# Attention of 64 sample rows against a cache: keys in two sides on the partitions' halves, maps combined on VectorE, rows transposed

## What was changed

Each head's cached scores are made with the first 512 keys on the upper 64 partitions and the last 512 on the lower 64, a column group for each map: four products of 64 x 64 weights. The own scores stand on the upper half only. Maxima and sums of the two sides are exchanged between the halves with small copies. VectorE subtracts the second map from the first, scaled, over 576 columns; TensorE transposes the result; the division by the first map's sum moves to the eviction. GpSimd stages the own keys in a block-diagonal buffer (kd) instead of the queries (qd).

```diff
@@ pool_stage_s
-                    nc.gpsimd.tensor_copy(qd[h % 2][64 * m:64 * m + 64, 64 * m:64 * m + 64],
-                                          qT[1][64 * m:64 * m + 64, h, 2 * P:NT[1]]).then_inc(z_qs, 1)
+                    nc.gpsimd.tensor_copy(kd[h % 2][64 * m:64 * m + 64, m, :],
+                                          kT[64 * m:64 * m + 64, h, SEQ:T]).then_inc(z_ks, 1)
@@ pe_sample
+        SIDES = (slice(0, DEC), slice(DEC, P))
+        OLD = PAST // 2
+        OWN = slice(P, 2 * P)
...
-                for c in range(2):
-                    mm = nc.tensor.matmul(misc[:, c, :], qd[b][:, :], kTc[b][:, c * 512:(c + 1) * 512],
-                                          start=True, stop=True)
+                for m in range(2):
+                    for side in range(2):
+                        mm = nc.tensor.matmul(misc[SIDES[side], m, :], qT[1][SIDES[m], h, 2 * P:NT[1]],
+                                              kTc[b][SIDES[m], side * OLD:(side + 1) * OLD], start=True, stop=True,
+                                              skip_group_check=True)
...
-                nc.tensor.matmul(misc[:, 3, 0:DEC], qd[b][:, :], kT[:, h, SEQ:T], start=True, stop=True,
-                                 skip_group_check=True).then_inc(z_own, 1)
+                nc.tensor.matmul(misc[0:DEC, 3, OWN], qT[1][:, h, 2 * P:NT[1]], kd[b][:].rearrange("p m n -> p (m n)"),
+                                 start=True, stop=True, skip_group_check=True).then_inc(z_own, 1)
...
-                for kt in range(PAST // P):
-                    nc.tensor.matmul(misc[:, 2, kt * DEC:(kt + 1) * DEC], exS[b][:, kt * P:(kt + 1) * P], dw[b][:, :],
-                                     start=True, stop=True, skip_group_check=True)
-                nc.tensor.matmul(misc[:, 3, DEC:2 * DEC], exS[b][:, PAST:PAST + P], dw[b][:, :],
-                                 start=True, stop=True, skip_group_check=True).then_inc(z_pt, 1)
+                for kt in range(OLD // P):
+                    nc.tensor.transpose(misc[:, 2, kt * P:(kt + 1) * P], exS[b][:, 0, kt * P:(kt + 1) * P], ident[:])
+                nc.tensor.transpose(misc[0:DEC, 3, 3 * P:4 * P], exS[b][:, 0, OLD:OLD + DEC], ident[:]).then_inc(z_pt, 1)
...
-                wait(pe, z_exp, min(2 * h + 4, 2 * NH))
+                wait(pe, z_exp, min(4 * h + 8, 4 * NH))
@@ dve_sample
-                V.reduce_max(st[:, 0:1], misc[:, 0:2, :].rearrange("p c n -> p (c n)"), axis=AX.X).then_inc(z_big, 1)
+                V.reduce_max(st[:, 0:2], misc[:, 0:2, :], axis=AX.X).then_inc(z_big, 1)
...
+                V.tensor_copy(st[upper, 4:6], st[lower, 0:2]).then_inc(z_st, 1)
+                V.tensor_tensor(st[upper, 0:2], st[upper, 0:2], st[upper, 2:4], ALU.max).then_inc(z_st, 1)
+                V.tensor_copy(st[lower, 4:6], st[upper, 0:2]).then_inc(z_st, 1)
+                V.tensor_tensor(st[:, 0:2], st[:, 0:2], st[:, 4:6], ALU.max).then_inc(z_st, 1)
+                V.tensor_scalar(st[:, 6:8], st[:, 0:2], -SCALE, None, ALU.mult).then_inc(z_max, 1)
...
-                V.tensor_tensor(st[:, 4:5], st[:, 4:5], st[:, 5:6], ALU.add).then_inc(z_sum, 1)
-                V.reciprocal(st[:, 7:8], st[:, 4:5]).then_inc(z_sum, 1)
-                V.tensor_tensor(st[:, 6:7], st[:, 7:8], small[:, 4:5], ALU.mult).then_inc(z_sum, 1)
-                V.tensor_scalar(dw[h % 2][:, :], fold[:, :], st[:, 6:7], None, ALU.mult).then_inc(z_w, 1)
+                V.tensor_tensor(st[upper, 8:10], st[upper, 8:10], st[upper, 10:12], ALU.add).then_inc(z_sum, 1)
+                V.tensor_copy(st[upper, 12:14], st[lower, 8:10]).then_inc(z_sum, 1)
+                V.tensor_copy(st[lower, 12:14], st[upper, 8:10]).then_inc(z_sum, 1)
+                V.tensor_tensor(st[:, 8:10], st[:, 8:10], st[:, 12:14], ALU.add).then_inc(z_sum, 1)
+                V.reciprocal(st[:, 14:16], st[:, 8:10]).then_inc(z_sum, 1)
+                V.scalar_tensor_tensor(out=st[:, 16:17], in0=st[:, 8:9], scalar=small[:, 1:2], in1=st[:, 15:16],
+                                       op0=ALU.mult, op1=ALU.mult).then_inc(z_sum, 1)
+                V.scalar_tensor_tensor(out=e[:, 0, :], in0=e[:, 1, :], scalar=st[:, 16:17], in1=e[:, 0, :],
+                                       op0=ALU.mult, op1=ALU.add).then_inc(z_pr, 1)
@@ act_sample
-                A.activation(exS[b][:, 0:PAST], misc[:, 0:2, :].rearrange("p c n -> p (c n)"), ACT.Exp, scale=SCALE,
-                             bias=st[:, 3:4], accum_out=st[:, 4:5]).then_inc(z_exp, 1)
-                A.activation(exS[b][:, PAST:PAST + DEC], misc[:, 3, 0:DEC], ACT.Exp, scale=SCALE,
-                             bias=st[:, 3:4], accum_out=st[:, 5:6]).then_inc(z_exp, 1)
+                for m in range(2):
+                    A.activation(exS[b][:, m, 0:OLD], misc[:, m, :], ACT.Exp, scale=SCALE, bias=st[:, 6 + m:7 + m],
+                                 accum_out=st[:, 8 + m:9 + m]).then_inc(z_exp, 1)
+                    A.activation(exS[b][0:DEC, m, OLD:], misc[0:DEC, 3, P + m * DEC:P + m * DEC + DEC], ACT.Exp, scale=SCALE,
+                                 bias=st[0:DEC, 6 + m:7 + m], accum_out=st[0:DEC, 10 + m:11 + m]).then_inc(z_exp, 1)
```

More of the change, by code:

```diff
@@ L321, in build @@
         nrm = km("nrm", [P, 2, 5 * NH])
-        stz = km("stz", [P, 2, 8])
-        fold = km("fold", [P, DEC])
-        dw = [km(f"dw{s}", [P, DEC]) for s in range(2)]
+        stz = km("stz", [P, 2, 20])
         xa = Map(qa_at)
@@ L347, in build @@
         kTc = [xa(f"kTc{s}", [P, PAST]) for s in range(2)]
-        qd = [xa(f"qd{s}", [P, P]) for s in range(2)]
+        kd = [xa(f"kd{s}", [P, 2, DEC]) for s in range(2)]
         junk.append(xa("junk1", [P, P]))
@@ L354, in build @@
         xa = Map(v_at)
-        exS = [xa(f"exS{s}", [P, PAST + P]) for s in range(2)]
-        pTS = [xa(f"pTS{s}", [P, (PAST // P + 1) * DEC]) for s in range(2)]
+        exS = [xa(f"exS{s}", [P, 2, PAST // 2 + DEC]) for s in range(2)]
+        pTS = [xa(f"pTS{s}", [P, PAST // 2 + DEC]) for s in range(2)]
         assert xa.at <= v_at + 4 * 4 * D
@@ L590, in after_whole @@
             wait(pool, x_ready[1], lows_issued[1])
-        qd_issued = [0]
-        z_qs = sem("sample_queries_staged")
+        kd_issued = [0]
+        z_ks = sem("sample_keys_staged")
         def after_halves(pool):
             wait(pool, s_c, halves_issued[0])
-            wait(pool, z_qs, qd_issued[0])
+            wait(pool, z_ks, kd_issued[0])
         def pool_in(pool, f, h, p, beside=None):
@@ L1082, in dve_lam @@
             link(dve, V.tensor_scalar(small[:, 1:2], small[:, 1:2], -LAM_INIT, None, ALU.add))
-            link(dve, V.memset(small[0:DEC, 4:5], 1.0))
-            link(dve, V.tensor_copy(small[DEC:P, 4:5], small[DEC:P, 1:2]))
             yield
@@ L1845, in build @@
         s_sq = sem("o_squares_summed")
-        s_zq = sem("sample_queries_cleared")
+        s_zk = sem("sample_keys_cleared")
         v_mx = sem("v_stats")
@@ L1852, in build @@
         z_big = sem("sample_cached_maxima")
+        z_clear = sem("sample_tails_cleared")
         z_st = sem("sample_stats")
@@ L1856, in build @@
         z_sum = sem("sample_sums")
-        z_fold = sem("sample_fold")
-        z_w = sem("sample_weights")
+        z_norm = sem("sample_heads_normalised")
+        z_pr = sem("sample_probabilities")
         z_pt = sem("sample_p_transposed")
@@ L1885, in pool_stage_s @@
             for b in range(2):
-                nc.gpsimd.memset(qd[b][:, :], 0.0).then_inc(s_zq, 1)
-            pool.wait_ge(s_zq, 2)
+                nc.gpsimd.memset(kd[b][:].rearrange("p m n -> p (m n)"), 0.0).then_inc(s_zk, 1)
+            pool.wait_ge(s_zk, 2)
             for h in range(NH):
@@ L1892, in pool_stage_s @@
                 for m in range(2):
-                    nc.gpsimd.tensor_copy(qd[h % 2][64 * m:64 * m + 64, 64 * m:64 * m + 64],
-                                          qT[1][64 * m:64 * m + 64, h, 2 * P:NT[1]]).then_inc(z_qs, 1)
-                qd_issued[0] += 2
+                    nc.gpsimd.tensor_copy(kd[h % 2][64 * m:64 * m + 64, m, :],
+                                          kT[64 * m:64 * m + 64, h, SEQ:T]).then_inc(z_ks, 1)
+                kd_issued[0] += 2
                 if h:
@@ L2088, in scores @@
                 b = h % 2
-                pe.wait_ge(z_qs, 2 * h + 2)
                 pe.wait_ge(s_kl[b], 16 * (h // 2 + 1))
                 if h:
-                    pe.wait_ge(z_exp, 2 * h)
+                    pe.wait_ge(z_exp, 4 * h)
                 else:
+                    pe.wait_ge(s_rope, 4 * NH)
                     pe.wait_ge(s_exp, 4 * ITEMS)
-                for c in range(2):
-                    mm = nc.tensor.matmul(misc[:, c, :], qd[b][:, :], kTc[b][:, c * 512:(c + 1) * 512],
-                                          start=True, stop=True)
+                for m in range(2):
[3 more added lines that the diff above has]
+                                              skip_group_check=True)
                 mm.then_inc(z_sc, 1)
```

(83 more changed lines are left out.)

## The computation

```python
def diff_attend(q, q_pos, segments, lam):
    scale = HEAD_DIM ** -0.5
    scores = []
    for k, _, k_pos in segments:
        s = jnp.einsum('bqhmd,bkhmd->bhmqk', q, k).astype(jnp.float32) * scale
        ...
    p = jax.nn.softmax(jnp.concatenate(scores, axis=-1), axis=-1)
    p = p[:, :, 0] - lam * p[:, :, 1]
    ...
    for k, v, _ in segments:
        n = k.shape[1]
        out = out + jnp.einsum('bhqk,bkhe->bqhe', p[..., start:start + n].astype(v.dtype), v)
```

## Where the time went without the edit

| what | value |
|---|---|
| median of three runs | 2351.42 us |
| the profiled execution | 2352.45 us |
| its span | 2350.6 us |
| mean granted TensorE clock | 0.987 of full speed |
| TensorE matmul busy | 2257.9 us (96%) |
| VectorE busy | 1519.6 us (65%) |
| ScalarE busy | 1155.4 us (49%) |
| GpSimd busy | 581.1 us (25%) |
| TensorE, VectorE, ScalarE busy in the stretch 1925 to 2023 us, 98 us long | 96.34, 58.04, 47.60 us |

### Its profile

How to read it: one execution, slowest core, us unless ns; L and a number is a source line. 1 busy time by engine, 2 the same in 40 slices (tenths; PEclk the granted TensorE clock), 3 DMA queues, 4 the chain that set the end, 5 groups by cost and what they waited for, 6 DMA issues and landing times. The chain is left out here.

```text
span 2350.6 us, 42458 instructions
## 1 busy us (share of the span) xinstructions
PE 2257.9 (96%) x17067; PEld 2215.2 (94%) x17067; DVE 1519.6 (65%) x2284; ACT 1155.4 (49%) x1947; POOL 581.1 (25%) x499
## 2 busy tenths in 40 slices
PE   8999999999998998999999999999999999899997
PEld 8989999999998998999999999999999998889997
DVE  6888768656788677444474575655677665465444
ACT  4445543555644556433355465655466554354332
POOL 3256401123210253111251123011352011142110
PEclk9999999999999999999999999999999999999999
DMA  9567676454665455555569655544556456355552
GB/s 249 167 185 225 183 217 187 123 170 135 201 214 169 126 168 149 183 149 149 147 187 288 187 159 172 153 122 138 146 156 189 134 150 185 108 146 162 145 155 79
DMA packets 702292, 391.11 MB, mean 166 GB/s; under 512 B 25001, under 2 KB 689042, under 8 KB 702098
## 3 DMA queue, kind: packets, MB, share of 16 engines
q1 hardware_dynamic: 662720, 332.44, 49.3%
q10 hardware_dynamic: 39378, 55.96, 7.0%
HBM read 366.53 MB, written 21.82 MB: 165 GB/s over the span
## 5 line engine op out<-in xcount | busy, mean ns | idle before, releaser
L473 DVE TENSOR_TENSOR wl<-raw,wh 128x1024 fp32r<-128x1024 f32 (+1 forms) x640 | 795.2, 1243 | 469.0 <-ACT wh L467 467.2
L489 PE MATMUL tile_ps<-xh,wh 128*128 128x256 f32 (+1 forms) x3520 | 1056.8, 300 | 29.1 <-DVE wl L473 16.4
L490 PE MATMUL tile_ps<-xl,wh 128*128 128x256 f32 (+1 forms) x3520 | 1038.6, 295 | 0.0
L491 PE MATMUL tile_ps<-xh,wl 128*128 128x256 f32 (+1 forms) x3520 | 1038.2, 295 | 0.0
L467 ACT CAST wh<-raw 128x1024 fp32r<-128x1024 f32 (+1 forms) x640 | 655.4, 1025 | 753.0 <-PE tile_ps L491 743.7
L489 PEld LDWEIGHTS tile_ps<-xh,wh 128*128 128x128 f32 x3520 | 668.6, 190 | 39.1 <-DVE wl L473 21.0
L490 PEld LDWEIGHTS tile_ps<-xl,wh 128*128 128x128 f32 x3520 | 668.4, 190 | 1.0 <-issue 0.2
L491 PEld LDWEIGHTS tile_ps<-xh,wl 128*128 128x128 f32 x3520 | 668.5, 190 | 0.0
L605 POOL TENSOR_TENSOR hl<-hf,hh 128x256 fp32r<-128x256 f32 (+1 forms) x176 | 247.9, 1408 | 1285.4 <-ACT hh L531 1284.8
L489 PE MATMUL tile_ps<-hh,wh 128*128 128x320 f32 (+1 forms) x1472 | 444.0, 302 | 12.8 <-POOL hl L605 10.2
L490 PE MATMUL tile_ps<-hl,wh 128*128 128x320 f32 (+1 forms) x1472 | 433.7, 295 | 0.0
(11 more groups left out here) (295 smaller groups left out, 1773.9 us busy)
## 6 DMA issues: line engine op xcount, KB each, us to landing
raw<-in_ffn_w_in_dram SPq DMA_DIRECT2D x352, 512.0 KB, 3.8
raw<-in_ffn_w_out_dram SPq DMA_DIRECT2D x128, 448.0 KB, 3.6
raw<-in_ffn_w_out_dram SPq DMA_DIRECT2D x64, 512.0 KB, 3.9
raw<-in_ssm_w_glu_dram SPq DMA_DIRECT2D x32, 512.0 KB, 3.8
raw<-in_attn_w_kv_dram SPq DMA_DIRECT2D x32, 512.0 KB, 3.9
wt<-scr_w ACTq DMA_DIRECT2D x16, 512.0 KB, 4.2
cp<-scr_c ACTq DMA_DIRECT2D x16, 512.0 KB, 4.1
raw<-in_attn_w_q_dram SPq DMA_DIRECT2D x16, 512.0 KB, 3.7
```

The lines of the kernel that those rows point to most:

```text
L473: nc.vector.tensor_tensor(wl[n % WS][:, 0:k, :], raw[n % RAWS][:, 0:k, :], wh[n % WS][:, 0:k, :].bitcast(F32), ALU.subtract).then_inc(w_lo, 1)
L489: nc.tensor.matmul(o, wh[w][:, kk, :], xa, start=kk == 0, stop=False)
L490: nc.tensor.matmul(o, wh[w][:, kk, :], xb, start=False, stop=False)
L491: mm = nc.tensor.matmul(o, wl[w][:, kk, :], xa, start=False, stop=kk == ROWS[n] - 1)
```

## Forecast, written ahead of the run

The prediction took TensorE as hardly ever idle, with the other engines' chain nearly as long and lengthened by the change. It summed 2351.4 + 4.0 for five rounds - 1.4 for the last transposes = 2354 us, range 2345 to 2362.

## On the chip

The kernel needs nearly the same time, 0.36% more.

The changed kernel took 2359.51 us (median; 2354.66 to 2365.45) beside 2349.56 us for the kernel before (2346.44 to 2352.63): a ratio of 1.0036, 95% interval 1.0025 to 1.0047 (the quotient of the two medians, 1.0042, lies in it). By the ratio it is 8.5 us slower; the medians are 9.95 us apart. The profiled execution has a span of 2357.2 us against 2350.6.

The account below looks back on a forecast made before the run.

Parts of the forecast that it names:

- the price list: Stretch where the change acts: TensorE, busy 96.34 of 98 us, would seem to set the price by its time a head.
- transposes take about 0.55 us in place of folds of 1.97: TensorE, each head: five transposes replace eight folds and their pieces (16 records), saving 1.4 us a head.
- four quarter products take 2.15 us: Cached scores on TensorE: five steps of 0.43 us, 0.43 more than the 1.72 of two full products.
- the other side: Weight buffers' slack swallows the longer chain, TensorE's 7 us are had: 2344 us; faster by over 0.2% had 0.22.
- VectorE's chain grows by 1.6 us a head: VectorE, each head: six more small operations in maxima and sums, and a 576-column product for a 64-column one; about 1.6 us.
- ScalarE's four exponentials lengthen the loop: ScalarE, each head: four exponentials instead of two, counted with the longer chain; no separate size given.
- five rounds get 0.8 us longer: Rounds of the sample's heads: five come out about 0.8 us longer, the others about even; 4.0 us added.
- the last transposes, with no tile behind them, give back 1.4 us: End of the sample's heads: the last transposes come out 1.4 us shorter, taken off the total.

## Review

### Why the prediction came out as it did

The change made the kernel 0.36% slower because it moved work from TensorE, which it relieved, to VectorE, whose steps stand in a loop with ScalarE's weight casts that was already nearly as long as TensorE's list. With VectorE's added work cut back and all the rest of the change kept, the kernel took 2345.99 us beside 2353.6 for the kernel before (0.9968, 0.9955 to 0.9981); with only that kind of work added to the kernel before, it took 2373.84 beside the same 2353.6 (1.0093). The loss has two parts: TensorE waits for VectorE, and after some of the waits it works at half the clock. From the first folds or transposes to the end of the sample's attention, its part for short, the profiled executions took 107.40 us before and 114.47 after. TensorE's work in it got 14.3 us shorter, its idle time 15.1 longer (8.3 to 23.4), and work at half the clock cost at most 6.3, an estimate from 13.8 us of it after and 1.1 before.

The forecast was 2354 us from a kernel taken at 2351.42; 2359.51 beside 2349.56 lies on the forecast side and within the range, at three to four times the forecast step of 2.6 us. The outcome held likeliest, a time within 0.2% (0.43), did not come; slower by over 0.2% had 0.35. The mechanism that decided the sign, VectorE's longer list in the loop, was the right one. That the sum came as near as it did is in part luck, since wrong terms stood on both sides.

- That TensorE's time is the price list in this stretch, if nothing else grows: true of the kernel before (busy for 96.34 us of the 98 from 1925 to 2023 us) and not of the kernel after, as the prediction itself went on to say. The changed kernel had TensorE busy 83.01 of 98 us, and with its score products made twice, some 7 us more of TensorE's work, it was no slower (1.0018 of the kernel before, beside 1.0036).
- That the transposes take about 0.55 us in place of folds of 1.97: about right; in the chain of waits the first four and the fifth take 0.74, and the ninth fold, left out of the 1.97, goes too (0.22).
- That four quarter products take 2.15 us, 0.43 more than the two full ones: wrong. They took 1.02 us, 0.7 less. The step took the prompt's 1.06 us for eight half-length records as "only the second record of one product overlaps the first of the next". The same rows also fit another reading: each part of the array works off its own records without waiting for the others, four of 0.21 us on each half there, two of 0.43 us on each quarter here, plus about 0.2. The quarter products tell the two apart, and the second holds. The Trainium skill ("TensorEngine Tiling (Array Packing)", section "Key Properties") says that different tiles can load weights and multiply in parallel, and its section "The Solution" lists 64 x 64 as four independent tiles; the 1.02 us agrees.
- So TensorE's list got shorter by about 1.9 us a head and not 0.9: 1.4 from the transposes and 0.7 from the scores, less 0.2 for the own scores (0.36 us after 0.17). It didn't show, because it lay off the path. Of these 15 us about 7.5 are had when VectorE's added work is cut; then TensorE waits for ScalarE's exponentials and copies (3.3 and 1.5 us) more than for VectorE's score maxima (2.1). That this is near the 7 us that the prediction priced for the other side is chance: 0.9 us a head was the wrong relief.
- That VectorE's chain grows by 1.6 us a head: right in kind, 2.1 in the trace. Six small operations, 0.16 us each and 0.19 to 0.20 apart, make 1.2; the 576 columns in place of 64 make 0.56, a hand-over ahead of them 0.22, and the eviction, which the prediction left out, 0.13. The small ones counted more: with the exchanges between the halves left out and the wide operation kept the ratio is 0.9975, with the wide operation cut to 64 columns and the exchanges kept 0.9999.
- That ScalarE's four exponentials lengthen the loop: with two a head the ratio is 1.0028, not distinguishable from the change.
- That five rounds get 0.8 us longer, 4 us in all: the six rounds from the first to the seventh set of transposes took 90.03 us after 84.55, 0.9 each, 5.5 in all. The size was nearly right by luck. The four rounds in which TensorE kept the full clock grew by 0.1 to 0.7 us, and the two with a stretch at half the clock by 1.8 and 1.9. VectorE's chain alone did less than the prediction said, and the clock, which it did not have, made up for it.
- That the last transposes, with no tile behind them, give back 1.4 us: this is the term that failed. From the last folds to the end of the sample's part the kernel before took 11.2 us and the changed one, from its last transposes, 12.6. TensorE had its transposes done sooner, but ScalarE's copy of them stood behind a cast that waited for VectorE, late by a weight split, and the output product then ran at half the clock, 1.97 us against 1.09. With the scores made twice, where that product had the full clock, the end took 11.3 us: even so nothing was given back. The chain of waits there, after the change:

```profile
2027.98 0.42 DVE hf L559
...
2028.73 0.58 ACT pTS L2267
2029.47 1.97 PE misc L2133 x16
```

- What the prediction did not have at all is the clock. It fell to 1.2 GHz after several of the waits. Its 6.3 us are an estimate of the most that it cost in the one profiled execution, and nearly as much as the whole 7.1. That execution does not stand alone: the mean granted clock over the whole kernel was 0.984 in the ten executions after, and 0.986 and 0.987 in two sets of executions of the kernel before. How much of the 8.5 us by the ratio is the clock and how much the waits alone stays open: the run with the scores made twice kept the full clock up to the end of the heads and came out 4 us below the change by the ratios, but its interval overlaps the change's. The waits for VectorE come first in either case, since cutting VectorE's work took both away: idle time fell from 23.4 to 13.1 us and work at half the clock from 13.8 to 4.5.

### What to carry to other kernels

When engines take turns in a loop, price a change on every engine of the loop, not only on the busiest: 2 us a head taken from a TensorE that was 98% busy brought a loss, because 2 us a head went to VectorE, which was only 59% busy. Small dependent operations on 64 x 2 values are not small there, since six of them, each 0.16 us, weighed more than 512 added columns of one wide operation. A stall on TensorE can cost more than its length, since the tiles behind it may run at half the clock: here three rounds of seven had some 3.4 us at half the clock each.

### What the runs showed of the hardware that was not expected

- Four products of 64 x 64 weights on the four quarters of the array, 512 columns in f32 each, took 1.02 us together, where two full products of 512 columns took 1.72 us. One record of 512 columns is 0.43 us, so two records on each quarter are 0.86 us, and all four quarters ran nearly at once.
- In the kernel before with only VectorE's work added, TensorE waited for VectorE's score maxima ahead of its folds in seven rounds, 2.1 us at the longest, and the sixteen records of the folds took 3.39 and 3.27 us in two rounds, 2.33 in one, and 1.97 us in the other rounds of the chain of waits: the granted clock fell to 0.50, 1.2 GHz, and the mean of the stretch was 0.91. In the changed kernel with the scores made twice it stayed at 1.00 in the stretch, with waits for the maxima of 1.8 us at the longest. The longest wait does not settle it alone: with two exponentials a head the waits for the maxima were those of the changed kernel (14.0 us, 2.7 at the longest), and TensorE worked at half the clock for 7.9 us and not 13.8.
